# Attention inner loops of a hybrid encoder layer: two units' scores back to back, and both exponentials ahead of the pair's other work

## The chip, the cores and the metric

The kernel runs on all 8 cores of one Trainium2 chip. The metric is the device time in microseconds of the slowest core. Each core computes 2,048 of the 16,384 tokens (two sequences of 8,192, four cores on each) and never talks to the others: it loads the 512 neighbouring tokens that its attentions need and projects them itself.

## The reference, cut to what matters

```python
h = rms_norm(x)                         # (2, 8192, 1024)
q_a, k_a, v_a, q_b, k_b, v_b, g_a, g_b = split(h @ w_in)
A  = neighbourhood_attention(q_a, k_a, v_a, rpb)      # 8 heads of 64, windows of 8 rows x 16 columns of tokens
Bm = sliding_window_attention(q_b, k_b, v_b, sink, t5)# 8 query heads on 2 key heads, +-128 tokens
y  = sigmoid(g_a) * (A @ w_branch_a) + sigmoid(g_b) * (Bm @ w_branch_b)
x  = x + y @ w_out
x  = x + (silu(rms_norm(x) @ w_gate) * (rms_norm(x) @ w_up)) @ w_down      # hidden 2816
```

Queries and keys are normalised per head. Both softmaxes are computed as exp(score) times a table that holds exp(bias), zero outside the window, and are divided by their sum at the end, which comes out of the values product as an extra column of ones.

## The kernel before, in words

The program for each engine is written out by hand, in order, and the engines meet at semaphores. An engine runs its own list strictly in the order of the code; an instruction that waits holds up all that stand behind it. TensorE's list (PE) goes: projections, then the two attention loops, then the branch and output products, then the feed-forward part.

**Attention A** is `NA = 80` units: `unitsA` runs over four column blocks, two halves of the heads, and ten key tiles. A unit n is: `scores_A(n)` on PE (four matmuls of 64 rows of the array, `lhsT` 64x128, with 64, 128 or 192 columns by the key tile; the two of a pair lie in different halves of the array's rows); `exp_A(n)` on ScalarE (ACT), from PSUM into one of three buffers PR; `weigh_A(n)` on VectorE (DVE), PR times the table into one of six buffers PT. Every other unit from the fourth of a group of ten on, a block of 64x2 queries is finished: `values_A(j)` (16 matmuls of 65 columns), `divide_A(j)` on DVE, and two units later `turn_A(j)` (two transposes on PE) and `out_A(j)` on ACT, which copies the result back from PSUM. `PV_AT` and `OT_AT` say at which unit; all of these units are odd.

**Attention B** is `NB = 48` units, n = 3t + j for query block t and neighbour j: `scores_B(n)` (two matmuls of 64 rows and 512 columns, one in each half of the array's rows), `exp_B(n)` over 1,024 columns into one of two buffers PRb, `weigh_B(n)` into one of six PTb. `values_B(t)` (24 matmuls of 65 columns) stands at unit n = 3t + 4, `divide_B(t)` at the same unit of DVE's list, directly behind `weigh_B(n)`; `turn_B(t)` on PE and `out_B(t)` on ACT stand at unit n = 3t + 6. `values_B(t)` waits until `out_B(t - 1)` has emptied the PSUM banks that it writes. `exp_B(n)` waits for `weigh_B(n - 2)`, whose buffer it takes.

**PSUM for the scores:** two pairs of banks, taken in turn, so the scores of unit n wait for the exponential of unit n - 2.

**The gate products** fill PE's list between these: 64 groups of eight 128x512 matmuls (full 128 rows of the array), `GMM_AT`: three products at each unit of A, five or six at each of B. A gate group g goes into one of two banks, so its first product waits for `gate_tanh(g - 2)` on ACT. GpSimd (POOL) turns the tanh into the sigmoid (`gate_sig`), and SyncE's queue (SP) stores it to DRAM (`gate_store`). There are three buffers th and three sg: tanh g waits for sigmoid g - 3, sigmoid g for the store of g - 3. `GATE_AT` says at which unit a group ends.

**Around the loops:** the queries reach QAT and QBT through transposing DMAs on SP's queue, and `scores_A(n)` for n < 8 waits for those of query tiles 2n and 2n + 1. Behind the loops PE's list has `turn_B(14)`, the first `branch`, `values_B(15)`, and so on.

The loops of PE stand at lines 609 to 630, those of ACT at 1031 to 1047. The loops of DVE (850 to 859), POOL and SP go unit by unit.

Of the kernel before, what the change touches and what calls it, by code (L numbers as in the profile page):

```python
# [83 lines left out]
def build_program():  # L84
# [180 lines left out]
    NA, NB, NGATE = 80, 48, 64  # L265
# [24 lines left out]
    PV_AT = {n: [j for j in range(32) if pv_unit(j) + 2 == n] for n in range(NA + NB)}  # L290
# [31 lines left out]
    def pe_program():  # L322
# [73 lines left out]
        def scores_A(n):  # L396
            hh, cb, kt = unitsA[n]
            q0, q1 = quads(kt)
            nq = 64 * (q1 - q0 + 1)
            b0 = 2 * (n % 2)  # L400
            if n == 0:
                PE.wait_ge(s_qn, 34)
            elif n == 1:
                PE.wait_ge(s_tanh, 2)
            else:
                PE.wait_ge(s_expA, n - 1)
            if n < 8:
                for t in (2 * n, 2 * n + 1):
                    PE.wait_ge(s_qT[t % 4], 32 * (t // 4 + 1))
            for pl in range(2):  # L410
                p = 2 * hh + pl
                for par in range(2):
                    hp = 64 * par
                    k0 = kt * 256 + 4 * SPAN[cb]
                    ins = PE.matmul(bank(b0 + par)[:, pl * nq:(pl + 1) * nq],  # L415
                                    lhsT=KAT[hp:hp + 64, p, k0:k0 + 128],
                                    rhs=QAT[hp:hp + 64, 2 * q0:2 * q1 + 2, p, 32 * cb:32 * cb + 32],
                                    start=True, stop=True)
            ins.then_inc(s_sA, 1)

        def values_A(j):
            n = pv_unit(j)
            hh, cb, kt = unitsA[n]
            m, base, bk = j % 4, n - kt, 4 + j % 2
            if j < 2:
                PE.wait_ge(s_qn, 36)
                PE.wait_ge(s_zero, 1)
            else:
                PE.wait_ge(s_oA, j - 1)
            if j % 8 == 0:  # L430
                PE.wait_ge(s_va[(j // 8) % 2], 16 * (j // 16 + 1))
            for a, k in enumerate([2 * m + 1, 2 * m + 2, 2 * m, 2 * m + 3]):
                if k != 2 * m:
                    PE.wait_ge(s_mulA, base + k + 1)
                un = base + k
                c0 = {2 * m: 192, 2 * m + 1: 128, 2 * m + 2: 64, 2 * m + 3: 0}[k]
                for h in range(4):
                    hd = 4 * hh + 2 * (h % 2) + h // 2
                    ins = PE.matmul(bank(bk)[:, 65 * (hd % 4):65 * (hd % 4) + 65],  # L439
                                    lhsT=PT[un % 6][:, h, c0:c0 + 128],  # L440
                                    rhs=VA[(j // 8) % 2][:, k, hd * 65:hd * 65 + 65],
                                    start=(a == 0 and h == 0), stop=(a == 3 and h == 3))
            ins.then_inc(s_pvA, 1)

        def turn_A(j):
            pT = bankbf(4 + j % 2)[:, 528:784]
            PE.wait_ge(s_nA, j + 1)
            for c in range(2):
                ins = PE.transpose(out=pT[:, c * 128:(c + 1) * 128], in_=ot[j % 2][:, c * 128:(c + 1) * 128],
                                   identity=ident[:])  # L450
            ins.then_inc(s_otA, 1)

        def gate_product(m):
            g, c = m // 8, m % 8
            q, u = g // 4, g % 4
            if c == 0:
                if u == 0:
                    PE.wait_ge(s_wg[q % 4], 16 * (q // 4 + 1))
                if g < 4:
                    PE.wait_ge(s_qn, 35 if g >= 2 else 33)  # L460
                else:
                    PE.wait_ge(s_tanh, g - 1)
            ins = PE.matmul(bank(gate_bank(g)), lhsT=wgr[q % 4][:, c, :], rhs=hT[:, c, u * 512:(u + 1) * 512],  # L463
                            start=(c == 0), stop=(c == 7))
            if c == 7:
                ins.then_inc(s_gmm, 1)
# [5 lines left out]
        def scores_B(n):  # L472
            t, j = n // 3, n % 3
            b0 = 2 * (n % 2)
            if n < 2:
                PE.wait_ge(s_expA, 79 + n)
            else:
                PE.wait_ge(s_expB, n - 1)
            for g in range(2):
                ins = PE.matmul(bank(b0 + g), lhsT=KBT[g * 64:(g + 1) * 64, (t + j) * 128:(t + j + 1) * 128],  # L480
                                rhs=QBT[g * 64:(g + 1) * 64, t], start=True, stop=True)
            ins.then_inc(s_sB, 1)

        def values_B(t):
            if t == 0:
                PE.wait_ge(s_oA, 32)
                PE.wait_ge(s_vb, 18)
                PE.wait_ge(s_scale, 4)
            else:
                PE.wait_ge(s_oB, t)  # L490
            for j in range(3):
                n = 3 * t + j
                PE.wait_ge(s_mulB, n + 1)
                for h in range(8):
                    g = h // 4
                    ins = PE.matmul(bank(4 + g)[:, 65 * (h % 4):65 * (h % 4) + 65],
                                    lhsT=PTb[n % 6][:, h * 128:(h + 1) * 128], rhs=VB[:, t + j, g, :],
                                    start=(j == 0 and h % 4 == 0), stop=(j == 2 and h % 4 == 3))
            ins.then_inc(s_pvB, 1)

        def turn_B(t):
            PE.wait_ge(s_nB, t + 1)
            for r in range(4):
                pT = bankbf(4 + r // 2)[:, 528 + (r % 2) * 128:528 + (r % 2) * 128 + 128]
                ins = PE.transpose(out=pT, in_=otb[t % 2][:, r * 128:(r + 1) * 128], identity=ident[:])
            ins.then_inc(s_otB, 1)
# [99 lines left out]
        for g in range(3):  # L606
            gate(g)

        for n in range(NA):
            scores_A(n)  # L610
            for m in GMM_AT[n]:
                gate_product(m)
            for j in OT_AT[n]:
                turn_A(j)
            for j in PV_AT[n]:
                values_A(j)

        for n in range(NB):
            scores_B(n)
            for m in GMM_AT[NA + n]:  # L620
                gate_product(m)
            for j in OT_AT[NA + n]:
                turn_A(j)
            for j in PV_AT[NA + n]:
                values_A(j)
            if n % 3 == 0 and n >= 6:
                turn_B(n // 3 - 2)
            if n % 3 == 1 and n >= 4:
                values_B(n // 3 - 1)
        turn_B(14)  # L630

        for i, (kind, a, b) in enumerate(STEPS):
# [251 lines left out]
    def act_program():  # L884
# [46 lines left out]
        def exp_A(n):  # L931
            q0, q1 = quads(unitsA[n][2])
            nq = 64 * (q1 - q0 + 1)
            ACT.wait_ge(s_sA, n + 1)
            if n >= 3:
                ACT.wait_ge(s_mulA, n - 2)
            ACT.activation(out=PR[n % 3][:, 0:4 * nq].rearrange("p (b x) -> p b x", b=2),  # L937
                           in_=bank(2 * (n % 2), 2).rearrange("p (b x) -> p b x", b=2)[:, :, 0:2 * nq],
                           func=AF.Exp).then_inc(s_expA, 1)

        def out_A(j):
            hh, cb, kt = unitsA[pv_unit(j)]
            m = j % 4
            ACT.wait_ge(s_otA, j + 1)
            ACT.activation(out=QAT[:, 4 * m:4 * m + 4, 2 * hh:2 * hh + 2, 32 * cb:32 * cb + 32].rearrange("p t a x -> p a t x"),
                           in_=bankbf(4 + j % 2)[:, 528:784].rearrange("p (a t x) -> p a t x", a=2, x=32),
                           func=AF.Copy).then_inc(s_oA, 1)

        def gate_tanh(g):
            ACT.wait_ge(s_gmm, g + 1)  # L950
            if g >= 3:
                ACT.wait_ge(s_sig, g - 2)
            ACT.activation(out=th[g % 3][:], in_=bank(gate_bank(g)), func=AF.Tanh, scale=0.5).then_inc(s_tanh, 1)  # L953
# [74 lines left out]
        ACT.wait_ge(s_hT, NE)  # L1028
        for i in range(NV):
            ACT.wait_ge(s_vst[i], 16 * len(range(i, NE, NV)))  # L1030
        for n in range(NA):
            exp_A(n)
            for g in GATE_AT[n]:
                gate_tanh(g)
            for j in OT_AT[n]:
                out_A(j)

        ACT.wait_ge(s_mulA, NA)
        for n in range(NB):
            exp_B(n)  # L1040
            for g in GATE_AT[NA + n]:
                gate_tanh(g)
            for j in OT_AT[NA + n]:
                out_A(j)
            if n % 3 == 0 and n >= 6:
                out_B(n // 3 - 2)
        out_B(14)
        for i, (kind, a, b) in enumerate(STEPS):
            if i in TR_AT:
# [392 lines left out]
```

## Time and profile before

| what | value |
| --- | --- |
| median of the 3 runs shown | 1030.13 us |
| lowest and highest of them | 964.43 and 1052.61 us |
| profiled execution: first to last instruction of its slowest core | 963.9 us |
| the eight cores' spans in it | 957.9 to 963.9 us |
| PE busy in it | 932.9 us, 97% |
| PE's share of the chain that ended last | 84% |
| ACT, DVE, POOL busy | 332.8, 393.3, 254.2 us |

The profiled execution's own time is its span and what little lies around it; the run of 964.43 us is the only one shown that answers to the span, 0.5 us above it, and is taken as its time. The attention loops lie between 193.5 and 383.2 us of the span: A up to 292.7, B behind it.

The busy time of PE counts from a matmul's start to its modelled end. Matmuls overlap, so the price of a block of matmuls is read as the distance from its start to the start of the next block.

### The profile page before, as it was taken

The numbers are of one execution on the slowest core, as the hardware profiler recorded it, in microseconds if no ns is written. First come the engines' busy times: TensorE is split into PE (matmuls) and PEld (weight loads), VectorE is DVE, ScalarE is ACT, GpSimd is POOL, SyncE is SP. The second block draws the span as 40 slices with busy tenths as digits, with TensorE's granted clock in tenths as the row PEclk, the third lists the DMA queues.
The fourth block names the chain that finished last, engine by engine and source line by source line (L and its number), as shares of the span: only waits on it lengthen the run. The fifth ranks groups of instructions, "written<-read, shape, count | busy, mean of one in ns | idle before, by whom it ended". The sixth has DMA issues, their size and how long they took to land.

```text
span 963.9 us, 16483 instructions; the slowest of 8 cores (957.9 to 963.9 us)
## 1 busy us (share of the span) xinstructions
PE 932.9 (97%) x5686; PEld 446.3 (46%) x5686; DVE 393.3 (41%) x602; ACT 332.8 (35%) x540; POOL 254.2 (26%) x310
## 2 busy tenths in 40 slices
PE   4799899999999999999999999999999999999998
PEld 2465544444555445444444444444444444444443
DVE  3466548665655555787843221122111111121111
ACT  3466446377778777022232210011100110011100
POOL 5376568833222232654421500000000000000000
PEclk9999999999999999999999999999999999999999
DMA  8976556489746953699877891300022000310012
GB/s 197 238 163 122 95 106 106 77 151 187 150 95 118 208 137 101 159 237 271 254 176 151 165 143 65 109 1 1 1 88 88 1 1 1 131 44 0 1 45 87
DMA packets 62978, 107.78 MB, mean 112 GB/s; under 512 B 21937, under 2 KB 37809, under 8 KB 62514
## 3 DMA queue, kind: packets, MB, share of 16 engines
q1 hardware_dynamic: 50514, 69.89, 24.1%
q0 software_dynamic: 12384, 36.84, 24.1%
q8 instruction: 48, 0.79, 0.4%
q14 instruction: 32, 0.26, 0.1%
HBM read 107.84 MB, written 27.83 MB: 141 GB/s over the span
## 4 chain that ended last, share of the span: by engine, by line
PE 84%; DMA 6%; POOL 4%; DVE 3%; issue 2%; ACT 1%; DVEq 0%; SPq 0%; POOLq 0%; ACTq 0%
PE ps L573 32%; PE ps L667 16%; PE ps L463 10%; PE ps L340 9%; PE ps L543 5%; DMA gts<-sg 3%; POOL rstd L1097 3%; DMA xt<-xe 3%; PE ps L519 3%; PE ps L527 3%; PE ps L415 2%; PE ps L439 2%; DVE ssq L691 1%; PE ps L480 1%; DVE qn L706 1%
## 5 line engine op out<-in xcount | busy, mean ns | idle before, releaser
L573 PE MATMUL ps<-hT,WGU 128*128 128x512 bf16 x1408 | 306.0, 379 | 0.0
L573 PEld LDWEIGHTS ps<-hT,WGU 128*128 128x128 bf16 x1408 | 137.5, 98 | 165.3
L1004 ACT ACTIVATE sgb<-ps 128x512 f32<-128x512 f32 x88 | 52.5, 597 | 359.6 <-PE ps L573 359.6
L807 DVE TENSOR_TENSOR uT<-ps,sgb 128x512 bf16<-128x512 f32 x88 | 60.9, 692 | 247.8 <-ACT sgb L1004 247.8
L667 PE MATMUL ps<-WD,uT 128*128 128x512 bf16 x704 | 152.6, 379 | 0.0
L463 PE MATMUL ps<-hT,wgr 128*128 128x512 bf16 x512 | 133.0, 382 | 0.4 <-DVE qq L706 0.4
L667 PEld LDWEIGHTS ps<-WD,uT 128*128 128x128 bf16 x704 | 69.0, 98 | 83.0
L1097 POOL TENSOR_TENSOR rstd<-ssq,mhalf 128x10 f32<-128x10 f32 (+2 forms) x36 | 94.4, 2623 | 39.5 <-DVE ssq L691 39.5
L1112 POOL TENSOR_SCALAR sg<-th 128x512 bf16<-128x512 f32 x64 | 41.6, 653 | 134.8 <-ACT th L953 82.1
L880 DVE TENSOR_TENSOR x2t<-ps,x2t 128x1024 f32<-128x1024 f32 x16 | 19.6, 1225 | 131.8 <-PE ps L667 131.8
L463 PEld LDWEIGHTS ps<-hT,wgr 128*128 128x128 bf16 x512 | 39.5, 97 | 51.8 <-issue 19.3
L937 ACT ACTIVATE PR<-ps 128x768 bf16<-128x768 f32 (+2 forms) x80 | 54.3, 685 | 17.6 <-PE ps L415 13.6
L543 PE MATMUL ps<-Wout,yT 128*128 128x512 bf16 x256 | 60.3, 379 | 0.0
L729 DVE TENSOR_TENSOR PT<-PR,tabAsb 128x256 bf16<-128x256 bf16 (+2 forms) x96 | 43.7, 469 | 29.4 <-ACT PR L937 26.3
L960 ACT ACTIVATE PRb<-ps 128x1024 bf16<-128x1024 f32 x48 | 49.3, 1027 | 15.2 <-PE ps L480 14.1
L1128 POOL TENSOR_TENSOR yT<-t1s,t2s 128x512 bf16<-128x512 f32 x32 | 40.4, 1265 | 39.6 <-DVE t2s L783 36.5
L752 DVE TENSOR_TENSOR PTb<-PRb,tabBsb 128x1024 bf16<-128x1024 bf16 x48 | 33.7, 703 | 37.1 <-ACT PRb L960 36.7
L910 ACT ACTIVATE sq<-ps 128x640 f32<-128x640 f32 (+2 forms) x36 | 30.3, 842 | 47.5 <-PE ps L340 47.2
L691 DVE TENSOR_REDUCE ssq<-sq 128x10 f32<-128x650 f32 (+2 forms) x36 | 36.1, 1002 | 25.4 <-ACT sq L910 24.2
L976 ACT ACTIVATE h2b<-xt 128x1024 bf16<-128x1024 f32 x16 | 16.9, 1057 | 84.9 <-DVE xt L791 84.9
L953 ACT ACTIVATE th<-ps 128x512 f32<-128x512 f32 x64 | 38.2, 597 | 7.2 <-PE ps L463 5.5
L543 PEld LDWEIGHTS ps<-Wout,yT 128*128 128x128 bf16 x256 | 24.9, 98 | 30.1 <-issue 0.4
(104 smaller groups left out, 940.4 us busy)
## 6 DMA issues: line engine op xcount, KB each, us to landing
xt<-xe SPq DMA_DIRECT2D x29, 512.0 KB, 8.5
WGU<-w_gu POOLq DMA_DIRECT2D x22, 512.0 KB, 8.5
gts<-sg SPq DMA_DIRECT2D x64, 128.0 KB, 3.8
gl<-gts SPq DMA_DIRECT2D x32, 256.0 KB, 7.9
out<-xt SPq DMA_DIRECT2D x16, 512.0 KB, 7.5
x2t<-out SPq DMA_DIRECT2D x16, 512.0 KB, 3.2
out<-x2t SPq DMA_DIRECT2D x16, 512.0 KB, 2.6
WD<-w_dn POOLq DMA_DIRECT2D x22, 256.0 KB, 20.2
```

Of the source, the lines that this page charges most:

```text
L340: ins = PE.matmul(pb, lhsT=src[:, c, c0:c0 + 128], rhs=Wsb[group][:, c, :], start=(c == 0), stop=(c == 7))
L463: ins = PE.matmul(bank(gate_bank(g)), lhsT=wgr[q % 4][:, c, :], rhs=hT[:, c, u * 512:(u + 1) * 512], start=(c == 0), stop=(c == 7))
L543: ins = PE.matmul(bank(6 + x % 2), lhsT=yT[u % 2][:, k, i * 128:(i + 1) * 128], rhs=Wout[:, k, half * 512:(half + 1) * 512], start=(k == 0 ...
L573: ins = PE.matmul(bank(2 * s + half), lhsT=WGU[j][:, half, c, :], rhs=hT[:, c, u * 512:(u + 1) * 512], start=(c == 0), stop=(c == 7))
L667: ins = PE.matmul(bank(d0 + c), lhsT=uT[j][:, i * 128:(i + 1) * 128], rhs=WD[j][:, c * 512:(c + 1) * 512], start=(j == 0), stop=(j == NFC ...
L691: DVE.tensor_reduce(out=ssq[m % 3][:, 0:nh], in_=sq[m % 2][:, 0:nh, :], axis=AX.X, op=ALU.add).then_inc(s_red, 1)
L729: ins = DVE.tensor_tensor(out=PT[n % 6][:, :, 64 + c0:64 + c0 + w], in0=pv[:, :, s0:s0 + w], in1=tv[:, :, t0:t0 + w], op=ALU.mult)
L807: DVE.tensor_tensor(out=uT[j][:], in0=bank(2 * s + 1), in1=sgb[s][:], op=ALU.mult).then_inc(s_u, 1)
L937: ACT.activation(out=PR[n % 3][:, 0:4 * nq].rearrange("p (b x) -> p b x", b=2), in_=bank(2 * (n % 2), 2).rearrange("p (b x) -> p b x", b=2 ...
L960: ACT.activation(out=PRb[n % 2][:], in_=bank(b0, 2), func=AF.Exp).then_inc(s_expB, 1)
L1004: ACT.activation(out=sgb[s][:], in_=bank(2 * s), func=AF.Silu).then_inc(s_silu, 1)
L1097: POOL.tensor_tensor(out=rstd[s][:, 0:nh], in0=ssq[s][:, 0:nh], in1=mhalf[:, 0:nh], op=ALU.pow).then_inc(s_rstd, 1)
```

## The change

The two lists of PE and ACT are rewritten in pairs of units (n, n + 1), n even. PE: the scores of both, then the gate products of both, then the transposes and values products of both, in their old order. ACT: both exponentials, then the tanhs of both, then the copies of both. No instruction is added or dropped, no buffer, bank or wait is changed, and the lists of DVE, POOL and SP stay as they were.

```diff
@@ pe_program @@
-        for n in range(NA):
-            scores_A(n)
-            for m in GMM_AT[n]:
-                gate_product(m)
-            for j in OT_AT[n]:
-                turn_A(j)
-            for j in PV_AT[n]:
-                values_A(j)
-
-        for n in range(NB):
-            scores_B(n)
-            for m in GMM_AT[NA + n]:
-                gate_product(m)
-            for j in OT_AT[NA + n]:
-                turn_A(j)
-            for j in PV_AT[NA + n]:
-                values_A(j)
-            if n % 3 == 0 and n >= 6:
-                turn_B(n // 3 - 2)
-            if n % 3 == 1 and n >= 4:
-                values_B(n // 3 - 1)
+        for n0 in range(0, NA, 2):
+            pair = (n0, n0 + 1)
+            for n in pair:
+                scores_A(n)
+            for n in pair:
+                for m in GMM_AT[n]:
+                    gate_product(m)
+            for n in pair:
+                for j in OT_AT[n]:
+                    turn_A(j)
+                for j in PV_AT[n]:
+                    values_A(j)
+
+        for n0 in range(0, NB, 2):
+            pair = (n0, n0 + 1)
+            for n in pair:
+                scores_B(n)
+            for n in pair:
+                for m in GMM_AT[NA + n]:
+                    gate_product(m)
+            for n in pair:
+                for j in OT_AT[NA + n]:
+                    turn_A(j)
+                for j in PV_AT[NA + n]:
+                    values_A(j)
+                if n % 3 == 0 and n >= 6:
+                    turn_B(n // 3 - 2)
+                if n % 3 == 1 and n >= 4:
+                    values_B(n // 3 - 1)
         turn_B(14)
@@ act_program @@
-        for n in range(NA):
-            exp_A(n)
-            for g in GATE_AT[n]:
-                gate_tanh(g)
-            for j in OT_AT[n]:
-                out_A(j)
+        for n0 in range(0, NA, 2):
+            pair = (n0, n0 + 1)
+            for n in pair:
+                exp_A(n)
+            for n in pair:
+                for g in GATE_AT[n]:
+                    gate_tanh(g)
+            for n in pair:
+                for j in OT_AT[n]:
+                    out_A(j)
 
         ACT.wait_ge(s_mulA, NA)
-        for n in range(NB):
-            exp_B(n)
-            for g in GATE_AT[NA + n]:
-                gate_tanh(g)
-            for j in OT_AT[NA + n]:
-                out_A(j)
-            if n % 3 == 0 and n >= 6:
-                out_B(n // 3 - 2)
+        for n0 in range(0, NB, 2):
+            pair = (n0, n0 + 1)
+            for n in pair:
+                exp_B(n)
+            for n in pair:
+                for g in GATE_AT[NA + n]:
+                    gate_tanh(g)
+            for n in pair:
+                for j in OT_AT[NA + n]:
+                    out_A(j)
+                if n % 3 == 0 and n >= 6:
+                    out_B(n // 3 - 2)
         out_B(14)
```

## Rows read from the trace of the kernel before

**Rows 1.** The page's head.
```profile
span 963.9 us, 16483 instructions; the slowest of 8 cores (957.9 to 963.9 us)
```

**Rows 2.** Windows of A and B: busy us (instructions) by engine, clock, DMA share, GB/s.
```profile
core 1: us, PE busy (x) PEld busy (x) DVE busy (x) ACT busy (x) POOL busy (x), PEclk, DMA share, GB/s
193.50:292.70 99.20, 98.60 (x1117) 49.09 (x1116) 60.87 (x157) 77.31 (x140) 30.88 (x52) 1.00 0.73 142
292.70:383.20 90.50, 89.47 (x787) 43.38 (x785) 48.85 (x97) 71.47 (x97) 24.62 (x39) 1.00 0.65 148
```

**Rows 3.** Timeline in A, PE: start, duration, instructions merged; [idle before <-releaser].
```profile
226.13 0.82 PE L463 MATMUL ps<-hT,wgr 128*128 128x512 bf16 x3
226.88 0.34 PE L415 MATMUL ps<-QAT,KAT 64*128 64x192 bf16 x4
227.15 0.82 PE L463 MATMUL ps<-hT,wgr 128*128 128x512 bf16 x3
227.81 0.28 PE L449 MATMUL ps<-ident,ot 128*128 128x128 bf16 x2
...
228.50 0.28 PE L415 MATMUL ps<-QAT,KAT 64*128 64x128 bf16 x4
```

**Rows 4.** Weight loads of one score block in A, and its matmuls' mean by form.
```profile
226.88 0.11 PEld L415 LDWEIGHTS ps<-QAT,KAT 64*128 64x128 bf16 x4 [0.42 <-issue]
...
L415 PE MATMUL ps<-QAT,KAT 64*128 64x192 bf16 x160 | 13.6, 248 | 0.0
```

**Rows 5.** Timeline in B, PE: values, scores, scores, products, transposes, scores.
```profile
306.56 0.90 PE L496 MATMUL ps<-VB,PTb 128*128 128x65 bf16 x24
307.39 0.39 PE L480 MATMUL ps<-QBT,KBT 64*128 64x512 bf16 x2
...
308.90 0.39 PE L480 MATMUL ps<-QBT,KBT 64*128 64x512 bf16 x2
309.23 1.25 PE L463 MATMUL ps<-hT,wgr 128*128 128x512 bf16 x5
310.31 0.39 PE L505 MATMUL ps<-ident,otb 128*128 128x128 bf16 x4
310.63 0.39 PE L480 MATMUL ps<-QBT,KBT 64*128 64x512 bf16 x2
```

**Rows 6.** Timeline in B, ACT: exponential, copy; later exponential, tanh, copy in a run.
```profile
309.45 1.02 ACT L960 ACTIVATE PRb<-ps 128x1024 bf16<-128x1024 f32 x1 [0.48 <-PE ps L480]
...
310.85 0.61 ACT L964 ACTIVATE QBT<-ps 128x512 bf16<-128x512 bf16 x1
...
326.33 1.02 ACT L960 ACTIVATE PRb<-ps 128x1024 bf16<-128x1024 f32 x1 [0.21 <-PE ps L480]
327.25 0.59 ACT L953 ACTIVATE th<-ps 128x512 f32<-128x512 f32 x1
327.72 0.61 ACT L964 ACTIVATE QBT<-ps 128x512 bf16<-128x512 bf16 x1
```

**Rows 7.** Timeline in B, DVE: the division of block 0; then one weighing and its exponential.
```profile
307.67 0.16 DVE L759 TENSOR_TENSOR rdenB<-ps,sinkexp 128x8 f32<-128x8 f32 x1
...
308.23 0.69 DVE L767 TENSOR_TENSOR otb<-ps,rdenB 128x512 bf16<-128x512 f32 x1
...
334.94 0.69 DVE L752 TENSOR_TENSOR PTb<-PRb,tabBsb 128x1024 bf16<-128x1024 bf16 x1 [1.25 <-ACT PRb L960]
...
335.78 1.02 ACT L960 ACTIVATE PRb<-ps 128x1024 bf16<-128x1024 f32 x1 [1.01 <-DVE PTb L752]
```

**Rows 8.** Timeline in B: PE's only wait for another engine in this stage.
```profile
340.45 0.59 ACT L964 ACTIVATE QBT<-ps 128x512 bf16<-128x512 bf16 x1
...
341.30 0.90 PE L496 MATMUL ps<-VB,PTb 128*128 128x65 bf16 x24 [1.03 <-ACT QBT L964]
```

**Rows 9.** Timeline at A's start: scores of unit 6; SP's first load behind the transposes.
```profile
199.97 0.34 PE L415 MATMUL ps<-QAT,KAT 64*128 64x192 bf16 x4
...
201.10 0.37 SPq L1267 DMA_DIRECT2D VA<-vscr  x1
```

**Rows 10.** Waits for the tile sg in B's window: who waited, us in total, times.
```profile
  POOL sg L1112: 22.0, 5
```

## The prediction

> **What bounds the kernel now.** I read the page's head first, for the span on which the sum stands [rows 1]. Then the windows of the two attention stages: in A, PE is busy for 98.60 of 99.20 us and in B for 89.47 of 90.50, at full granted clock, while ACT has 77.31 and 71.47 [rows 2]. So PE's list sets the length of both stages: whatever shortens it there shortens the kernel, as long as nobody makes PE wait, and any wait put into it is paid in full. ACT is the next engine, with only a fifth of its time free. Then the timeline of PE, where the distance from one block's start to the next is its price.
>
> **What is removed: changes between half-row and full-row matmuls.** Three gate products take 0.75 us when scores follow (226.13 to 226.88) and 0.66 us when full-row transposes follow (227.15 to 227.81) [rows 3]: going over to the half-row scores costs 0.09. The scores of 192 columns take 0.27 us to the next product [rows 3]. The block lasts 0.34 us and one of its matmuls 0.248 [rows 3, 4], so the second two start 0.09 behind the first two: streaming is 2 x 0.09 = 0.18, and the other 0.09 is the way back to full rows. A pair makes one such round trip instead of two and saves 0.09 + 0.09 = 0.18 us. In A that is 40 x 0.18 = 7.2 us. In B the scores take 0.33 us (308.90 to 309.23); five products take 1.08 before transposes (309.23 to 310.31) and 308.90 - 307.39 - 0.33 = 1.18 before scores [rows 5]: 0.10 for the change, and a product 1.08 / 5 = 0.216. Second scores of 512 columns right behind the first should cost one such stream, 0.22, so a pair saves 0.33 - 0.22 + 0.10 = 0.21, and 24 pairs 5.0 us. Together **-12.2 us**.
>
> No trace row shows two score blocks back to back. Bounds: nothing is saved if the second pays like the first; all 12.2 if it streams. I take 12.2, because inside a block the four weight loads are through in 0.11 us, under the first matmuls' 0.248 [rows 4], though the last two go to the same halves as those.
>
> The Trainium skill, "TensorE: Matmul & The Clock Gate", section "What overlaps and what doesn't", speaks against the change: a weight load overlaps running matmuls only when its row group is another. By that rule the second block's loads would wait and the saving would be 0. The row inside a block disagrees.
>
> **What is moved, on PE.** In A nothing comes late. A pair lasts 0.27 + 0.18 + 6 x 0.22 + 0.69 (transposes and values, 227.81 to 228.50 [rows 3]) less the 0.09 of the change = about 2.4 us, and the scores of n and n + 1 need exponentials issued a whole pair earlier. One exception is at the start: `scores_A(7)` waits for the last query transposes, and SP, which waits for the same ones, gets on only at 201.10, while the scores of unit 6 stood at 199.97 [rows 9]. After the change unit 7's scores come directly behind unit 6's, at about 199.97 - 3 x 0.18 + 0.18 = 199.6, and wait until 201.1 with all six products behind them. Before, unit 7 came there anyway, with next to no wait. **+1.4 us.**
>
> In B, `turn_B(t-1)` stands at n = 3t + 3 and `values_B(t)` at 3t + 4. For odd t both are in one pair, and since the products have moved ahead of them they now stand side by side, seven times (pairs 6-7, 12-13, ..., 42-43). `values_B(t)` waits for `out_B(t-1)` on ACT. Five products and scores lay between them and hid it.
>
> How late is that copy? Measured from the pair's start (307.39 for the pattern). DVE's list is unchanged: `weigh_B(5)` stands behind `divide_B(0)`, which now waits for values at the end of the pair 4-5. Values to first division step 1.11 us, last step at 0.84 after the pair's start [rows 5, 7], 0.69 long: `weigh_B(5)` starts at 1.53. The second exponential needs its buffer and follows a weighing's start by 0.84 (334.94 to 335.78) [rows 7]: 2.37 instead of 0.55 (308.90 to 309.45 [rows 5, 6]) + 0.92. Exponential to tanh 0.92, tanh to copy 0.47 [rows 6]: the copy starts at 3.76. From the copy's start to the waiting values is 0.85 (340.45 to 341.30) [rows 8]: 4.61. PE arrives at 0.22 + 0.33 + 10 x 0.216 + 0.22 (the transposes' 0.32 [rows 5] less the change) = 2.93. A wait of 1.68 us in five pairs = 8.4. In the pair 12-13 two gate groups end, a second tanh adds 0.47: 2.15. In 6-7 they end with the first and ninth product, so the tenth waits for the first tanh at 3.29 + 0.85 = 4.14 instead of 2.49; then transposes 4.36, copy 4.90 (0.54 from transposes to copy [rows 5, 6]), values 5.75: 2.82. Sum **+13.4 us**.
>
> Three other pairs also end a group with the first or second product and start the next but one in the same pair (20-21, 34-35, 40-41). The tanh, now behind both exponentials, starts at 0.55 + 2 x 0.92 = 2.39, in the latter two at 2.54, because the copy of the pair before runs into them. PE waits until 3.24 or 3.39 instead of 2.49 or 2.71: 0.75 + 0.90 + 0.68 = **+2.3 us**.
>
> At the end, `values_B(14)` and `turn_B(14)` now stand side by side; unit 47's scores and products lay between. Values to division's end is 1.67 + 0.69 = 2.36, PE is there after 0.73: **+1.6 us**.
>
> Bounds for these waits: if each copy comes as late as the one before did, 1.03 [rows 8], the seven cost 7.2 and the others little, 9 in all; as worked out, 17.3. I take the worked-out value, as each piece has its row; the wait of rows 8 arose with a single unit's exponential ahead of the copy.
>
> That wait at 341.30 itself goes: ACT was held there by a late gate store, and PE will be later there: **-1.0 us**.
>
> POOL's and SP's lists are not touched. All their gate work hangs on the same tanhs, at most 2 us later than now.
>
> **Sum.** -12.2 + 1.4 + 13.4 + 2.3 + 1.6 - 1.0 = +5.5. The profiled execution's own time is 964.4; so **970 us**. The median of the runs shown, 1030.13, lies 66 us above that execution.
>
> **Rivals.**
> 1. *The gain survives.* Copies and tanhs come early enough, since ACT issues the copy while PE still works; then only the transposes' 1.4 remains: 964.4 - 12.2 + 1.4 - 1.0 = 953. For it: PE's one wait in B was 1.03 long. Against: nothing stands between transposes and values, and their round trip alone is 0.54 + 0.85.
> 2. *The second scores save nothing*: their loads wait as at the change to full rows. 970 + 12.2 = **982**, slower than before. Decides if the second block starts more than 0.2 us after the first two matmul pairs of A. Against: the loads of rows 4. This is what the page named above would give.
> 3. *Gate stores* become the wait. POOL waited 22.0 us in five waits for stores [rows 10], nearly all of it absorbed by three th, three sg and two banks. In the new order a tanh that waits for its sigmoid stands ahead of the copy that PE needs at once. Decides where a store is later than those buffers cover; if all of it came through, 970 + 22 = 992. Against: PE waits elsewhere give the stores time.
> 4. *The order does not come about*: scores n + 1 wait for the exponential n - 1. Then nothing is saved on either side, 964. Against: that exponential ends at 2.37 + 1.02 = 3.4, its pair at over 4.6.
>
> **Numbers.** Forecast 0.48 (964 to 976), gain survives 0.20 (951 to 962), no saving 0.13 (980 to 985), stores 0.14 (980 to 995), no effect 0.05. The edits alone give 951 to 990. The same program without any change was timed 66 and 88 us above the lowest run, and a median of a few runs of the changed one may lie there too; since 2 in 10 may be left out, the range reaches to 1038. Within 2%, about what a measurement of this kernel can tell from no change, is 945 to 984: 0.82. Slower 0.15 (most of rival 3, a little of 2), faster 0.03.
>
> **What would show it.** Scores rows in A merged to eight matmuls, lasting about 0.52 us, then six products; if their price is 0.45 to the next product, step one holds. PE waits of values_B for ACT's copy QBT: seven, 1.7 us on average; `gate_product` waiting for tanh in four pairs; scores_A waiting once for the transposes near 201; `turn_B(14)` waiting for DVE's otb. A's window should be near 93 us (99.2 - 7.2 + 1.4), B's near 102 (90.5 - 5.0 + 13.4 + 2.3 + 1.6 - 1.0). The prediction is wrong if those waits are missing, if the second scores are no cheaper than the first, or if the branch and feed-forward stages change their length.

## The result, and the profile after

The changed kernel takes 968.37 us (median of 8 runs, 965.79 to 969.94). The kernel before, in 8 runs by now, has a median of 964.12, and the ratio is **1.0046, 95% interval 1.0033 to 1.0059**: slower by 0.46% of 964, or 4.4 us. (The 1030.13 us that stood as its median before was the middle of three runs of which two had been disturbed; the comparisons leave such runs out.) The profiled execution took 965.79 us, the lowest of the eight; its span is 964.8.

The page of the changed kernel, its head, PE's row of the busy times, and the first line of the chain:

```profile
span 964.8 us, 16379 instructions; the slowest of 8 cores (960.3 to 964.8 us)
...
PE 915.7 (95%) x5582; PEld 450.0 (47%) x5686; DVE 393.4 (41%) x602; ACT 329.5 (34%) x540; POOL 252.5 (26%) x310
...
PE 85%; DVE 4%; issue 4%; POOL 3%; ACT 2%; DMA 1%; DVEq 0%; SPq 0%; ACTq 0%; POOLq 0%
```

PE's busy time fell by 17 us, partly because some of its records are missing (5582 matmuls for 5686 weight loads), and the span did not follow.

Where it went is seen stage by stage. The table gives, for every kernel, the distances between the start of the first scores of A, the first scores of B, the first branch product and the first feed-forward product (us; medians of the eight cores of the profiled execution):

| kernel | A | B | branch and output products, up to the first feed-forward product | ratio to before (95%) |
| --- | --- | --- | --- | --- |
| before | 98.35 | 89.32 | 102.6 | 1 |
| changed | 91.70 | 99.91 | 102.1 | 1.0046 (1.0033 to 1.0059) |
| a_pairs | 92.04 | 89.33 | 102.6 | 0.9932 (0.9915 to 0.9950) |
| b_pairs | 98.45 | 100.03 | 102.1 | 1.0116 (1.0100 to 1.0132) |
| act_unit_order | 93.63 | 94.13 | 102.1 | 0.9986 (0.9976 to 0.9995) |
| weigh_both_first | 92.16 | 96.45 | 102.1 | 1.0007 (0.9993 to 1.0021) |
| scores_split | 114.81 | 89.30 | 102.6 | 1.0185 (1.0166 to 1.0203) |
| turn_between | 92.43 | 90.91 | 102.1 | 0.9956 (0.9939 to 0.9973) |
| chosen_pairs | 91.74 | 87.82 | 102.4 | 0.9918 (0.9905 to 0.9932) |
| late_wy | 92.27 | 87.83 | 102.6 | 0.9934 (0.9917 to 0.9952) |
| turn_in_chosen | 92.59 | 87.23 | 102.5 | 0.9916 (0.9902 to 0.9930) |

From the first feed-forward product to the last instruction it is 476.7 us in all of them. So A won 6.65 us, B lost 10.6, and the part behind B won 0.5: together +3.5 us. The other 0.9 of the 4.4 is not placed; the 4.4 compares the slowest cores of many runs, the stages the median core of one.

The rows of A are less sharp than those of B. In the kernels with pairs in A, A differs by up to 3.3 us from core to core of one execution (90.2 to 93.5 in the changed kernel; in late_wy by 4.9), in the kernel before by 1.0. Differences of half a microsecond between two medians of A say nothing.

What PE waited for in the changed kernel (waits of engine PE over the span: who waited for whom, us in total, times, longest):

```profile
PE ps L496 <- ACT QBT L972: 9.6, 7, 1.9
...
PE ps L463 <- ACT th L961: 2.2, 4, 1.1
...
PE ps L415 <- DMA QBT<-qq: 1.6, 1, 1.6
PE ps L505 <- DVE otb L775: 1.6, 1, 1.6
```

Against one such wait in B before [rows 8], values_B now waits seven times for the copy, the gate products four times for a tanh, the scores once for the query transposes, and the last transposes once for the division. A wait as listed is somewhat shorter than the gap in PE's stream, as the modelled ends of the matmuls ahead reach into it.

PE's timeline in A of the changed kernel (start, duration, merged instructions):

```profile
241.01 0.65 PE L439 MATMUL ps<-VA,PT 128*128 128x65 bf16 x16
241.59 0.50 PE L415 MATMUL ps<-QAT,KAT 64*128 64x192 bf16 x8
242.03 1.47 PE L463 MATMUL ps<-hT,wgr 128*128 128x512 bf16 x6
243.33 0.28 PE L449 MATMUL ps<-ident,ot 128*128 128x128 bf16 x2
243.54 0.55 PE L415 MATMUL ps<-QAT,KAT 64*128 64x192 bf16 x8
244.02 1.47 PE L463 MATMUL ps<-hT,wgr 128*128 128x512 bf16 x5
```

Eight score matmuls stand in one block. Both units' scores at 243.54, all of 192 columns, take 0.48 us to the products, where one unit's took 0.27 [rows 3]; at 241.59 the same eight take 0.44. Six products follow in 1.30 (242.03 to 243.33), without the 0.09 that the change to scores had cost in their middle.

One of the seven pairs in B, PE, ACT and DVE:

```profile
319.69 0.90 PE L496 MATMUL ps<-VB,PTb 128*128 128x65 bf16 x24
320.52 0.60 PE L480 MATMUL ps<-QBT,KBT 64*128 64x512 bf16 x4
...
321.06 1.02 ACT L968 ACTIVATE PRb<-ps 128x1024 bf16<-128x1024 f32 x1 [1.22 <-PE ps L480]
...
321.33 0.69 DVE L775 TENSOR_TENSOR otb<-ps,rdenB 128x512 bf16<-128x512 f32 x1 [0.17 <-DVE rdenB L771]
...
321.94 1.28 DVE L760 TENSOR_TENSOR PTb<-PRb,tabBsb 128x1024 bf16<-128x1024 bf16 x2
322.72 1.02 ACT L968 ACTIVATE PRb<-ps 128x1024 bf16<-128x1024 f32 x1 [0.63 <-DVE PTb L760]
323.22 0.39 PE L505 MATMUL ps<-ident,otb 128*128 128x128 bf16 x4
323.64 0.59 ACT L961 ACTIVATE th<-ps 128x512 f32<-128x512 f32 x1
...
324.12 0.60 ACT L972 ACTIVATE QBT<-ps 128x512 bf16<-128x512 bf16 x1
...
324.97 0.90 PE L496 MATMUL ps<-VB,PTb 128*128 128x65 bf16 x24 [1.36 <-ACT QBT L972]
325.80 0.60 PE L480 MATMUL ps<-QBT,KBT 64*128 64x512 bf16 x4
```

This is the chain that was forecast. From the pair's start at 320.52: division's last step at 0.81, the weighing behind it at 1.42, the second exponential at 2.20 (0.63 of waiting for that weighing), tanh at 3.12, copy at 3.60, values at 4.45. The transposes had started at 2.70. Such a pair takes 5.28 us; before it took 3.97.

### The profile page after: what moved, and what is told of

Read it like the earlier page. It is cut to its first block, busy times and chain, and to the rows that moved or that the text cites. A ratio compares the mean times of both kernels' runs of the same rounds, so it can differ in the third digit from the quotient of the medians.

```text
span 964.8 us, 16379 instructions; the slowest of 8 cores (960.3 to 964.8 us)
## 1 busy us (share of the span) xinstructions
PE 915.7 (95%) x5582; PEld 450.0 (47%) x5686; DVE 393.4 (41%) x602; ACT 329.5 (34%) x540; POOL 252.5 (26%) x310
## 4 chain that ended last, share of the span: by engine, by line
PE 85%; DVE 4%; issue 4%; POOL 3%; ACT 2%; DMA 1%; DVEq 0%; SPq 0%; ACTq 0%; POOLq 0%
PE ps L573 31%; PE ps L675 16%; PE ps L340 10%; PE ps L463 9%; PE ps L543 5%; POOL rstd L1113 3%; PE ps L519 3%; PE ps L527 3%; PE ps L439 2%; PE ps L415 1%; PE ps L496 1%; DVE ssq L699 1%; PE ps L480 1%; DVE qn L714 1%; PE ps L555 1%
## 5 line engine op out<-in xcount | busy, mean ns | idle before, releaser
L463 PE MATMUL ps<-hT,wgr 128*128 128x512 bf16 x478 | 117.4, 380 | 6.0 <-issue 2.5
L463 PEld LDWEIGHTS ps<-hT,wgr 128*128 128x128 bf16 x512 | 44.7, 98 | 65.0 <-issue 19.2
L968 ACT ACTIVATE PRb<-ps 128x1024 bf16<-128x1024 f32 x48 | 47.3, 1023 | 24.8 <-PE ps L480 20.4
L945 ACT ACTIVATE PR<-ps 128x768 bf16<-128x768 f32 (+2 forms) x80 | 50.6, 684 | 10.6 <-PE ps L415 9.2
```

The source lines that it names most:

```text
L968: ACT.activation(out=PRb[n % 2][:], in_=bank(b0, 2), func=AF.Exp).then_inc(s_expB, 1)
```

## The experiments

In all of them the work is that of the reference; only the order of instructions differs. Ratios stand in the table above.

**a_pairs** and **b_pairs**: one part of the change alone.

```diff
 # a_pairs, against the changed kernel (PE; ACT likewise)
-        for n0 in range(0, NB, 2):
-            ...
+        for n in range(NB):            # B unit by unit, as before
+            scores_B(n)
+            ...
 # b_pairs: the same with range(0, NA, 2) back to range(NA), B in pairs
```

> Only attention A goes in pairs, on PE and ACT; B as before. Theory (each pair makes one trip between full-row and half-row matmuls instead of two, and ACT's copies in A are never awaited at once): A's stage shortens by 6.6 us as in the changed kernel (98.35 to 91.7, median of the cores), B stays 89.3; total -6.7 us, ratio 0.993, one wait of scores_A for the query transposes of 1.1 to 1.6 us. Rival (the earlier A crowds the gate stores or the loads of B, so that part of the gain comes back later): B longer than 89.3 by over 1 us, ratio above 0.995.

> Only attention B goes in pairs. Theory (the copy out_B, the tanhs and the last division are awaited at once): B's stage grows by 10.6 us as in the changed kernel, A stays 98.35; ratio 1.011, the sum of both parts being the whole, +4.4. Rival (the two parts influence each other through gate stores): B's stage off 99.9 by more than 1.5 us.

Measured 0.9932 and 1.0116, A 92.04 and B 100.03. The parts add up: -6.6 and +11.2 us by the ratios, +4.6 together, against +4.4. The halves hardly touch each other, and the rivals in both expectations fall. The first part by itself is a version that beats the kernel before.

**act_unit_order**: PE in pairs, ACT's list back in unit order.

```diff
# ACT; the loop over A (exp_A, gate_tanh, out_A) likewise
-        for n0 in range(0, NB, 2):
-            pair = (n0, n0 + 1)
-            for n in pair:
-                exp_B(n)
-            ...
+        for n in range(NB):
+            exp_B(n)
+            for g in GATE_AT[NA + n]:
+                gate_tanh(g)
+            ...
+            if n % 3 == 0 and n >= 6:
+                out_B(n // 3 - 2)
```

> PE in pairs as in the change, ACT's list as before (exponential, tanh, copy by unit). Theory: in the seven pairs the copy then starts with the transposes (0.54 behind them) and the values wait 1.17 us instead of 1.5 to 2.4; the tanh waits of the gate products (1.9 us in three pairs, and that inside pair 6-7) go; only the last wait of 1.75 for the division stays. B's stage 99.9 - 5.7 = 94.2, total about 962.7, ratio to the kernel before 0.998 to 0.999. Rival (ACT's order is free, PE's order alone makes the loss): ratio stays at 1.0046. Other rival (the second exponential, now behind the copy, comes too late for the scores two units on): B's stage over 100 and waits of scores_B for PRb.

B 94.13 (94.2 expected), ratio 0.9986. The seven pairs take 4.87 us each instead of 5.28 to 6.17, and of the tanh waits 0.14 us in units 40 and 41 are left. In its timeline the values follow the start of the transposes by 1.33 us (323.12 to 324.45), which is the bare round trip over ACT:

```profile
323.12 0.39 PE L505 MATMUL ps<-ident,otb 128*128 128x128 bf16 x4
324.45 0.90 PE L496 MATMUL ps<-VB,PTb 128*128 128x65 bf16 x24 [0.94 <-ACT QBT L972]
```

So of B's loss 5.8 us are ACT's order and the rest PE's. Against that, the last pair of B got longer (6.11 instead of 5.75). What I had not expected: A became 1.9 us longer (93.63 against 91.70; 93.1 to 94.6 on the cores, against 90.2 to 93.5). There the scores waited for an exponential (`PE ps L415 <- ACT PR L945`, 1.0 us in two waits on five cores, the slowest among them, and 0.4 in one on the others), which in the changed kernel doesn't occur. That is up to 1.0 of the 1.9 us; 0.6 more stand at units 18 and 19, whose wait comes and goes in all these kernels (see chosen_pairs). Both exponentials first is better in A and worse in B.

**weigh_both_first**: the changed kernel, and DVE's list of B in pairs.

```diff
-        for n in range(NB):
-            weigh_B(n)
-            ...
-            if n % 3 == 1 and n >= 4:
-                divide_B(n // 3 - 1)
+        for n0 in range(0, NB, 2):
+            pair = (n0, n0 + 1)
+            for n in pair:
+                weigh_B(n)
+            for n in pair:
+                ...                    # the divisions of both
```

> The change, and DVE's list in B in pairs too: both weighings ahead of the pair's divisions. Theory (the second exponential of the seven pairs is held by a weighing that stands behind a division): it starts at 1.47 instead of about 2.3 us after the pair's start; waits of the values fall from 1.5 to 1.2 in five pairs, from 2.0 to 1.3 in pair 12-13, from 2.4 to about 1.5 in pair 6-7: 3.4 us less in B, ratio 1.001. Rival (the copy waits only for the transposes and its own round trip): no change, ratio 1.0046.

B 96.45, 3.5 us less, ratio 1.0007, as forecast. The five ordinary pairs went from 5.28 to 4.87, pair 12-13 from 5.78 to 5.19, pair 6-7 from 6.17 to 5.49. So the weighing behind the division was a link of the chain.

**scores_split**: the kernel before, with the suspected cost doubled.

```diff
@@ scores_A
             for par in range(2):
                 ...                    # the two matmuls of this half
+            if pl == 0:
+                gate_product(GMM_AT[n][0])
@@ the loop over A
-            for m in GMM_AT[n]:
+            for m in GMM_AT[n][1:]:
```

> The kernel before, with the first of each unit's three gate products put between the two halves of scores_A (two matmuls, product, two matmuls). The work is the same; PE goes from half rows to full rows and back once more in each of the 80 units. Theory (such a round trip costs 0.19 us): A's stage grows by 80 x 0.19 = 15.2 us to 113.5, ratio 1.016. Rival (in the change it was not the switch but something else of the order that shortened A, e.g. fewer waits): A's stage stays near 98.4, ratio 1.000.

A grew from 98.35 to 114.81 (113.5 forecast), within 0.01 us the same on all cores: 16.5 us for 80 round trips, **0.206 us each** (the ratio, from the slowest cores, makes it 17.8 us in all). PE's timeline in it, one unit (line 465 is the gate product): two score matmuls, product, two score matmuls, two products, transposes.

```profile
224.18 0.23 PE L415 MATMUL ps<-QAT,KAT 64*128 64x128 bf16 x2
224.34 0.39 PE L465 MATMUL ps<-hT,wgr 128*128 128x512 bf16 x1
224.66 0.23 PE L415 MATMUL ps<-QAT,KAT 64*128 64x128 bf16 x2
224.82 0.60 PE L465 MATMUL ps<-hT,wgr 128*128 128x512 bf16 x2
225.27 0.28 PE L451 MATMUL ps<-ident,ot 128*128 128x128 bf16 x2
```

A product followed by scores takes 0.32 us (224.34 to 224.66), one in a row of them 0.216 [rows 5]: 0.10 for that way. Products that go over to other full-row matmuls, the transposes, pay nothing (0.66 for three [rows 3]), so the price belongs to the change between half rows and full rows. What costs the time inside such a change, no run here separates.

**turn_between**: the turn moved away from the values.

```diff
 # against weigh_both_first; PE (at the old place turn_B and out_B stay for odd n only)
             for n in pair:
                 scores_B(n)
-            for n in pair:
-                for m in GMM_AT[NA + n]:
-                    gate_product(m)
+            for m in GMM_AT[NA + n0]:
+                gate_product(m)
+            if n0 % 3 == 0 and n0 >= 6:
+                turn_B(n0 // 3 - 2)
+            for m in GMM_AT[NA + n0 + 1]:
+                gate_product(m)
 # ACT
             for n in pair:
                 exp_B(n)
+            if n0 % 3 == 0 and n0 >= 6:
+                out_B(n0 // 3 - 2)
             for n in pair:
                 for g in GATE_AT[NA + n]:
                     gate_tanh(g)
```

> The change, with both weighings first on DVE, and in the seven pairs that hold turn_B and values_B the turn put between the products of the two units; ACT takes the copy behind both exponentials, ahead of the tanhs. Theory (the values wait for the copy only because they stand right behind its transposes): the copy starts at 2.39 us and the values wait 0.3 us instead of 1.1 to 1.8; the waits for tanhs stay (and grow to 1.2 in pair 6-7), and so does the last one for the division. B's stage 91.3 us (96.45 with the weighings alone), ratio 0.995. Rival (the copy is late because ACT itself is full in B): the seven waits stay over 0.8 us, ratio over 0.999.

B 90.91 (91.3 expected), ratio 0.9956. No wait of the values for the copy is listed any more; of PE's waits in B those for tanhs and for the division are left:

```profile
PE ps L463 <- ACT th L967: 2.1, 4, 0.7
PE ps L505 <- DVE otb L778: 2.0, 3, 1.6
```

ACT is not too full: the copy had been late by its place. The run moved the transposes in PE's list and the copy in ACT's together, and does not say what each is worth.

**chosen_pairs**: pairs only where nothing comes late.

```diff
 # against the changed kernel; PE (ACT alike)
+            if (n0 % 6 == 0 and n0 >= 6) or n0 == 46:      # in B
+                for n in pair:
+                    ...                # the unit order of before
+                continue
+            if n0 == 6:                                    # in A
+                ...                    # the unit order of before
+                continue
 # ACT, the pairs of B
             for n in pair:
                 exp_B(n)
-            for n in pair:
                 for g in GATE_AT[NA + n]:
                     gate_tanh(g)
```

> Pairs only where nothing comes late: in A all but units 6 and 7, in B 16 of 24 pairs (not the seven with turn_B and values_B, nor the last), the rest in unit order; in B's pairs ACT takes the tanh of unit n ahead of the exponential of n + 1. Theory: A 91.7 - 0.9 = 90.8 us, B 89.3 - 16 x 0.2 = 86.1; total 10.8 less than before, 953, ratio 0.989, with PE waiting for no copy and no tanh in B. Rival (pairs next to single units bring waits of their own): B 88 or more, ratio above 0.991.

955.06 us, ratio 0.9918, where 953 and 0.989 were forecast; B and A both missed. B is 87.82 instead of 86.1: the seven pairs in unit order take 4.22 us, where they took 3.97 before. Their values of the block ahead now stand at the end of a pair, one unit closer to the transposes, and these wait for the division:

```profile
317.75 1.25 PE L463 MATMUL ps<-hT,wgr 128*128 128x512 bf16 x5
...
318.25 0.69 DVE L799 TENSOR_TENSOR otb<-ps,rdenB 128x512 bf16<-128x512 f32 x1 [0.17 <-DVE rdenB L795]
...
319.09 0.38 PE L505 MATMUL ps<-ident,otb 128*128 128x128 bf16 x4
```

Five products take 1.08 before transposes [rows 5] and 1.34 here, as the division ends at 318.94: 7 x 0.25 = 1.8 us, not shown as a wait since it hides behind the modelled end of the products. And A is 91.74 instead of 90.8. Leaving units 6 and 7 single moved most of the wait for the query transposes instead of removing it: units 6 to 9 take 5.47 us against 5.66. And units 18 and 19 take 3.09 us where they took 2.41 in the changed kernel. These are medians of cores that fall apart: without a wait the pair takes 2.28, with it about 3.3, and 3.3 stood on four cores here and on two in the changed kernel. That is the next case.

**late_wy**: the loads of the branch weights moved in POOL's list.

```diff
-            if n >= 8 and n % 4 == 0 and n < 40:
-                load_wy((n - 8) // 4)
+            if n >= 28 and n % 4 == 0 and n < 60:
+                load_wy((n - 28) // 4)
```

> chosen_pairs with the eight loads of the branch weights WY, which GpSimd issues at units 8 to 36 of A, moved to units 28 to 56. In every paired kernel units 16 and 17 of A take 3.1 us instead of 2.3, because the transposes wait for a division that stands behind weighings of 1.28 us (0.43 elsewhere); just then GpSimd, freed from an 8.7 us wait for a gate store, runs sigmoids and issues loads without a pause. Theory (the loads' issue on GpSimd slows VectorE beside it, and they lengthen the gate store): units 16 and 17 take 2.5 us or less, A 91.7 - 0.6 = 91.1. Rival (the burst of sigmoids or the DMA traffic of the VA load alone does it): 3.0 us or more, A unchanged.

(The expectation miscounted the units: they are 18 and 19.) In chosen_pairs, DVE and POOL in that stretch:

```profile
211.66 0.61 POOL L1161 TENSOR_SCALAR sg<-th 128x512 bf16<-128x512 f32 x1 [8.74 <-DMA gts<-sg]
212.16 2.65 DVE L761 TENSOR_TENSOR PT<-PR,tabAsb 128x768 bf16<-128x768 bf16 x3 [0.19 <-ACT PR L969]
212.23 0.59 POOL L1165 DMA_DIRECT2D WY<-w_y  x1
212.85 0.63 POOL L1161 TENSOR_SCALAR sg<-th 128x512 bf16<-128x512 f32 x1
213.42 0.59 POOL L1152 DMA_DIRECT2D wgr<-w_gt  x1
```

Three weighings take 2.65 us, one of them, of 128x512, 1.276 where 0.425 is the median of its size, while POOL, just let go by a gate store, works without a pause; the division comes late, then the transposes. With the loads moved, units 18 and 19 take 2.28 us, as forecast. But units 62 to 65, where the last of the moved loads now falls together with two others, took 5.64 instead of 4.31 (2.68 + 2.96 against 1.95 + 2.36; 4.31 on three cores, up to 7.8 on one), and A, 92.27, did not get shorter. The place of the loads moves the wait; it doesn't remove it.

The theory was wrong in one point, and the traces of all eleven kernels, with their 8,448 weighings of A, settle it. 5,515 of them ran while GpSimd neither computed nor issued, and 1,061 overlapped only the issue of a load: none of these took over 0.004 us more than the median of its size. Of the 1,872 that overlapped a sigmoid on GpSimd, 779 took over 0.1 us more, up to 1.45. Transfers went on beside most of them all (DMA share 0.73 in A [rows 2]). So it is the sigmoids that slow the weighing, not the issues and not the transfers. The loads decide only when GpSimd gets to its sigmoids, and whether they act through the gate stores is not shown. The Trainium skill, "GPSIMD Engine Reference", section "Key points", has GpSimd share its SBUF interfaces with VectorE, with contention for instructions with two SBUF inputs; the weighing is one, and these counts agree.

**turn_in_chosen**: chosen_pairs, with six of the seven pairs as in turn_between.

```diff
+            if n0 % 6 == 0 and n0 > 6:
+                ...                    # PE: scores of both, products of n, turn_B, products of n + 1, values_B
+                ...                    # ACT: both exponentials, out_B, tanhs
+                continue
-            if (n0 % 6 == 0 and n0 >= 6) or n0 == 46:
+            if n0 in (6, 46):
                 ...                    # unit order; DVE: both weighings first, but for 46
```

> chosen_pairs, with six of the seven pairs that hold turn_B and values_B paired too: scores of both, products of n, turn_B, products of n + 1, values_B; ACT both exponentials, copy, tanhs; VectorE both weighings ahead of the division. Theory: such a pair took 4.05 us in turn_between and 4.22 in chosen_pairs, so B goes from 87.8 to 86.8, total 1.0 less than chosen_pairs, ratio 0.991. Rival (the waits of the copy come back beside the other order): B 87.8 or more.

B 87.23, 0.6 us less (86.8 was forecast); the six pairs take 4.05 to 4.21 instead of 4.22. The ratio, 0.9916, is that of chosen_pairs within the intervals. Both are about 0.8% faster than the kernel before.

## Why the prediction was right or wrong, point by point

The mechanism held: the saving per pair, the seven copies, the tanhs and the last division all came, each at the place that was named. Two steps failed: the term of the seven copies, which was too large, and the step from the sum to a claim about the time. The rest are smaller misses, and since they have both signs, the nearness of +5.5 forecast and +4.4 measured is in part luck.

- **How large a difference can be told.** The text took "within 2%" as about what a measurement can tell from no change. The interval of the result is 0.26% wide in all, so +0.46% is a slowdown clear of the noise. The case "forecast" with its +0.6% was in fact a forecast of *slower*, and the chances, counted at 2%, hid that and gave slower only 0.15.
- **The reference time.** 970 stood 60 us below the shown median, 1030.13, and 6 above the profiled execution. The second was the comparison that counted. The upper end of 1038 was no part of the sum; the edits' own bounds, 951 to 990, hold the time.
- **Sizes of terms**, in the order of the sum:
  - *Round trips*, forecast 0.18 us in A and 0.21 in B. Measured 0.206 in scores_split; most pairs of A went from 2.49 to 2.28 and those of B from 3.97 to 3.76, 0.21 in both, and one pair of A in five 0.17. So A saves 8.2 instead of 7.2, and A and B together 13.2 instead of 12.2. The shares 0.09 read between rows with two decimals were each up to 0.01 short.
  - *Query transposes*, +1.4: 0.9 on the median core. Units 0 to 9 took 11.81 us against 11.90, although five round trips, 1.0 us, were gone. From core to core it was nothing to 1.7; the 1.4 was read from one core.
  - *The seven copies*, +13.4: 5 x 1.51 + 2.0 + 2.4 = 12.0 (pairs after, 5.28, 5.78, 6.17, less 3.77). This is the step of the sum that missed most. The division started 0.84 behind the pair's start in the sum and 0.81 here; the weighing started 0.61 behind that, not 0.69; the exponential followed the weighing by 0.78, not 0.84. With it the five ordinary pairs lost 0.16 us less than forecast each. A tanh held the products of pair 6-7 less long.
  - *Three tanh waits*, +2.3: 0.62 + 0.74 + 0.53 = 1.9.
  - *The last division*, +1.6: values and transposes 2.49 us apart instead of 0.74, 1.75.
  - *The credit* of 1.0 for the old wait [rows 8]: it stood on the profiled core and not on the others, whose B took 89.3, not 90.5. Against the median core there was nothing to credit.
  - B in all: -5.0 + 12.0 + 1.9 + 1.75 = +10.6, as measured.
- **Terms put at nothing.** "In A nothing comes late" did not hold on four of the eight cores: there PE waits for a division in units 16 to 19, 0.6 to 1.0 us. (Two cores of the kernel before have such a wait too.) With what the query transposes took, A saved 6.65 us and not 8.2. And the part behind B, whose change of length the prediction had named as a sign of being wrong, became 0.5 us shorter (102.1 against 102.6). In the kernel before, the transposes of B's last block and the branch product behind them start 0.60 us apart (387.11 to 387.71 on core 0), 0.2 of it a listed wait for DVE's t1s; in the changed kernel 0.23 (391.03 to 391.26 on core 0).
- **Rival 1**, the gain survives: false; chosen_pairs, at 955 us, shows an order in which it nearly does. **Rival 2**, second scores save nothing: false. In the changed kernel two units' scores of B take 0.54 us to the first product (316.76 to 317.30 in the timeline), where one unit's took 0.33 [rows 5]. By the rule of the Trainium skill ("TensorE: Matmul & The Clock Gate", "What overlaps and what doesn't") the second block's loads, aimed at the same row groups, should have waited; here they don't. **Rival 3**, gate stores: POOL waited 4.8 us for them in B, less than the 22.0 of before [rows 10], since PE came later. In A a long wait for a store comes just ahead of the slow weighings above (8.74 us, and 0.8 us of waiting of the transposes behind it); that the store causes it is not shown. **Rival 4**: false, the scores stand back to back (x8, x4). Only units 4 and 5 won nothing by it (2.59 us against 2.53).

That ACT's order helps A (by 0.4 to 1.0 us of waits for exponentials in act_unit_order) stood nowhere in the prediction, which took A's order on ACT as free.

## What to carry to other kernels

Where matmuls on half the rows and on all of them alternate, group them: each round trip cost 0.206 us here. Before grouping, look at what stood between two dependent items before the grouping: work that is pulled ahead of them uncovers their round trip over other engines (here 1.33 us from transposes to the values that need their bank), and an engine whose list was not regrouped (VectorE) can hold one whose list was. Regroup only where the distance of every such pair stays, and judge a change of half a percent by several runs of both kernels that agree among themselves: neither the median of the first three (1030.13) nor the two profiled executions alone (964.43 and 965.79, +1.4 us) give the 4.4.

## What the runs showed of the hardware

- Half-row matmuls behind half-row ones on the same rows stream on: two units of scores of 512 columns take 0.54 us, one 0.33. Going from full rows to half rows and back costs 0.206 us in scores_split, 0.10 of it on the way to half rows.
- ScalarE in a run issues an exponential of 1,024 columns every 0.92 us though one lasts 1.02 (322.72 to the tanh at 323.64).
- A weighing on VectorE of 0.43 us took 1.28 beside sigmoids on GpSimd. Beside GpSimd's issues of loads alone, none of 1,061 weighings was slower.
